# Two frozen row tiles of the first expert instead of one, and the ranking by later expert moved between steps

### What is the reference?

```python
m = mixer(x)                              # convolutions and a recurrence between two projections
x = layer_norm(ALPHA * x + m)             # 2080 tokens of 1024
g_idx = argmax(softmax(x @ w_router_group))          # 1 of 4 groups
top_v, top_i = top_k(e_logits_of_that_group, 2)      # 2 of its 4 experts
top_w = softmax(top_v) * g_gate
h = silu(x @ moe_w1[e]) * (x @ moe_w3[e]) * top_w    # for each of 16 experts, width 256
y = sum over the two experts of h @ moe_w2[e]
x = layer_norm(ALPHA * x + y)
```

### What does the change do?

A constant `FROZEN = 2` replaces the one reserved tile by two. The first places of expert 0 are then 256, both tiles are loaded without the plan, and both are transposed, split and multiplied by w1 and w3 ahead of step 0. `turn(0)` stands ahead of the last `counts` on TensorE. On VectorE the low parts of both tiles come before the weights' low parts, one of them between `places` and `plan_steps`. `later_experts` moves from before step 0 to the end of step 1 and includes the scan over tiles, `ranks` from step 0 to step 2, `slots` from 2 to 3, `records` from 3 to 4.

```diff
+FROZEN = 2
@@ reserve
-        dve.memset(self.start[:, 0:1], float(P))
-        self.then(dve, dve.tensor_scalar(self.run[:, 0:1], self.run[:, 0:1], float(P), None, ALU.max))
+        dve.memset(self.start[:, 0:1], float(FROZEN * P))
+        self.then(dve, dve.tensor_scalar(self.run[:, 0:1], self.run[:, 0:1], float(FROZEN * P), None, ALU.max))
@@ sync
+            sp.dma_start(xg[:, 1], xs_scr[P:2 * P, :]).then_inc(s_xg[1], 16)
+            for par in range(FROZEN):
+                sp.dma_start(gate[:, slot(par, 0)], g_scr[par * P:(par + 1) * P, :]).then_inc(s_g[par], 16)
             sp.wait_ge(s_plan, 1)
...
-            ahead = [load(1, 1), load(2, 0)]
+            ahead = load(2, 0)
             next_weights(sp, 1)
             sp.wait_ge(rt.s_gs, 16 * TOPK * NT)
-            load_gate(1, 1, 0, ahead[0])
-            load_gate(2, 0, 1, ahead[1])
+            load_gate(2, 0, 1, ahead)
@@ tensor: output, count_later, step
-                if early(s, 1):
-                    pe.wait_ge(s_tot2, 1)
...
-                pe.matmul(ps_o[1][:, 0:NT * NE], consts[:, C_TRI:C_TRI + P], of, start=True, stop=True)
-                pe.matmul(ps_o[0][:, 0:NT * NE], consts[:, C_ONE:C_ONE + P], of, start=True, stop=True).then_inc(s_cnt2, 1)
+                pe.matmul(line(below), consts[:, C_TRI:C_TRI + P], line(later), start=True, stop=False)
+                pe.matmul(line(below), ones, line(tot2), start=False, stop=True)
+                pe.matmul(total, ones, inc2[:, :, NT - 1], start=True, stop=True).then_inc(s_cnt2, 1)
...
-                if early(s, 1):
-                    count_later()
-                else:
+                if not early(s, 1):
                     output(s - 1, ...)
...
-                if left:
+                if left and not early(s, 1):
                     hidden(s + 1, ...)
+                if isinstance(s, int) and s == 1:
+                    count_later()
@@ tensor: ahead of the steps
-            rt.counts(pe, LAST, ps_c, squares[:, 1], squares[:, 2])
-            turn(0, 0, 0, squares[:, 0])
...
+            turn(0, 0, 0, squares[:, 0])
+            rt.counts(pe, LAST, ps_c, squares[:, 1], squares[:, 2])
             pe.wait_ge(ew.s_13hi, 2)
-            first_part(xt_hi, w13_hi, s_xhi, 1)
+            first_part(0, xt_hi, w13_hi, s_xhi, 1)
+            turn(1, 1, 0, squares[:, 0])
+            first_part(0, xt_lo, w13_hi, s_xlo, 1)
+            first_part(1, xt_hi, w13_hi, s_xhi, 2)
...
-            first_part(xt_lo, w13_hi, s_xlo, 1)
-            first_part(xt_hi, w13_lo, s_13lo, 2).then_inc(s_h, 1)
-            turn(1, 1, 0)
+            first_part(1, xt_lo, w13_hi, s_xlo, 2)
+            for s in range(FROZEN):
+                first_part(s, xt_hi, w13_lo, s_13lo, 2).then_inc(s_h, 1)
@@ vector
             def step(s, par, h, left, tiles):
                 if early(s, 1):
                     hidden(0, 0, 0)
-                    x_lo(1, 1)
-                    ranks()
                     dve.wait_ge(s_hid, 1)
                     return
...
                     ew.lo2(dve, expert + 1, at)
+                if isinstance(s, int) and s == 1:
+                    later_experts()
                 if isinstance(s, int) and s == 2:
+                    ranks()
+                if isinstance(s, int) and s == 3:
                     slots()
-                if isinstance(s, int) and s == 3:
+                if isinstance(s, int) and s == 4:
                     records()
-                if isinstance(s, int) and s == 4:
                     needed()
...
             rt.places(dve, LAST, ps_c)
+            x_lo(0, 0)
             dve.wait_ge(s_con, 16)
             plan_steps()
-            x_lo(0, 0)
+            x_lo(1, 1)
+            copy_plan()
             ew.lo13(dve, 0, first)
             ew.lo2(dve, 0, first)
-            later_experts()
```

More of the change, by code:

```diff
@@ L63 @@
 STORED, OFILL = 7, 8
+FROZEN = 2
 PLAN = 2 * ((STEPS - NT) // 2 + FTAIL)
-FILLS = 2 + 2 * NE + STEPS - STORED
+FILLS = 2 * FROZEN + 2 * NE + STEPS - STORED
 GROUPED = [(t, 2) for t in range(0, NT - 3, 2)] + [(NT - 3, 1), (NT - 2, 2)]
@@ L420, in mix_scalar @@
         act.wait_ge(s_zero, 1)
-        act.dma_start(xs_scr[P:2 * P, :], zero).then_inc(s_zo, 16)
-        act.dma_start(g_scr[P:2 * P, :], zero[:, 0:1]).then_inc(s_zo, 16)
+        for i in range(1, 1 + FROZEN):
+            act.dma_start(xs_scr[i * P:(i + 1) * P, :], zero).then_inc(s_zo, 16)
+            act.dma_start(g_scr[i * P:(i + 1) * P, :], zero[:, 0:1]).then_inc(s_zo, 16)
         for i in range(STORED + (NCH - 2) * OFILL, STEPS - NE):
@@ L1173, in moe_phase @@
         part = lambda i, n, e: v[i][:, n * NT * NE:(n + 1) * NT * NE].rearrange("p (a b) -> p a b", b=e)
-        tot2, inc2, later, big = part(0, 0, NT), part(0, 1, NT), part(1, 0, NE), part(1, 1, NE)
+        tot2, inc2, later, big = part(0, 0, NT), part(0, 1, NT), part(1, 0, NT), part(1, 1, NE)
         fcol = v[0][:, 2 * NT * NE:2 * NT * NE + 4 * NT].rearrange("p (a b) -> p a b", a=4)
@@ L1191, in moe_phase @@
         ps_c = ctx.enter_context(nc.psum_tensor("ps_cnt2", [P, 512], F32))
+        below, total = ps_c[:, 0:NT * NE].rearrange("p (e t) -> p e t", t=NT), ps_c[:, NT * NE:(NT + 1) * NE]
         s_con, s_vals, s_pp, s_plan = sem("s_con"), sem("s_vals"), sem("s_pp"), sem("s_plan")
@@ L1200, in moe_phase @@
         s_st = [sem(f"s_st{i}") for i in range(2)]
-        s_later, s_cnt2, s_tot2, s_need, s_row, s_pairs = (
-            sem(n) for n in ("s_later", "s_cnt2", "s_tot2", "s_need", "s_row", "s_pairs"))
+        s_later, s_cnt2, s_need, s_row, s_pairs = (
+            sem(n) for n in ("s_later", "s_cnt2", "s_need", "s_row", "s_pairs"))
         s_rec, s_put, s_fin, s_idf, s_eps = (sem(n) for n in ("s_rec", "s_put", "s_finin", "s_idf", "s_eps"))
@@ L1330, in _ @@
             sp.dma_start(consts[:, 0:NCONST], consts_in).then_inc(s_con, 16)
-            sp.dma_start(gate[:, slot(0, 0)], g_scr[0:P, :]).then_inc(s_g[0], 16)
+            sp.dma_start(xg[:, 1], xs_scr[P:2 * P, :]).then_inc(s_xg[1], 16)
+            for par in range(FROZEN):
+                sp.dma_start(gate[:, slot(par, 0)], g_scr[par * P:(par + 1) * P, :]).then_inc(s_g[par], 16)
             sp.wait_ge(s_plan, 1)
@@ L1449, in count_later @@
                 pe.wait_ge(s_later, 1)
-                of = later.rearrange("p t e -> p (t e)")
-                pe.matmul(ps_o[1][:, 0:NT * NE], consts[:, C_TRI:C_TRI + P], of, start=True, stop=True)
-                pe.matmul(ps_o[0][:, 0:NT * NE], consts[:, C_ONE:C_ONE + P], of, start=True, stop=True).then_inc(s_cnt2, 1)
+                pe.wait_ge(s_plan, 1)
+                line, ones = (lambda t: t.rearrange("p e t -> p (e t)")), consts[:, C_ONE:C_ONE + P]
+                pe.matmul(line(below), consts[:, C_TRI:C_TRI + P], line(later), start=True, stop=False)
+                pe.matmul(line(below), ones, line(tot2), start=False, stop=True)
+                pe.matmul(total, ones, inc2[:, :, NT - 1], start=True, stop=True).then_inc(s_cnt2, 1)
             def hidden(s, par, expert):
@@ L1482, in step, with first_part @@
                     turn(s + 2, par, h + 1)
-                if left:
+                if left and not early(s, 1):
                     hidden(s + 1, 1 - par, pe.value_load(plan[0:1, 0, bass.ds(s + 1, 1)], min_val=0, max_val=NE - 1))
-            rt.counts(pe, LAST, ps_c, squares[:, 1], squares[:, 2])
-            turn(0, 0, 0, squares[:, 0])
-            def first_part(x, w, there, count):
+                if isinstance(s, int) and s == 1:
+                    count_later()
+            def first_part(s, x, w, there, count):
                 pe.wait_ge(there, count)
                 for k in range(KT):
-                    mm = pe.matmul(ps_h[0][:], x[:, 0, k], w[:, first, k].rearrange("p o n -> p (o n)"),
+                    mm = pe.matmul(ps_h[s][:], x[:, s, k], w[:, first, k].rearrange("p o n -> p (o n)"),
                                    start=(there is s_xhi and k == 0), stop=(there is s_13lo and k == KT - 1))
                 return mm
+            turn(0, 0, 0, squares[:, 0])
+            rt.counts(pe, LAST, ps_c, squares[:, 1], squares[:, 2])
             pe.wait_ge(ew.s_13hi, 2)
-            first_part(xt_hi, w13_hi, s_xhi, 1)
+            first_part(0, xt_hi, w13_hi, s_xhi, 1)
+            turn(1, 1, 0, squares[:, 0])
+            first_part(0, xt_lo, w13_hi, s_xlo, 1)
+            first_part(1, xt_hi, w13_hi, s_xhi, 2)
             pe.wait_ge(s_con, 16)
@@ L1542, in step @@
                     act.activation(sil[:], ps_h[0][:, 0:FE], ACT.Silu).then_inc(s_sil, 1)
-                    x_hi(1, 1)
-                    residual(1, 1, 0)
                     act.wait_ge(s_sil, 1)
@@ L1571, in _ @@
             rt.gate_exp(act, LAST)
+            x_hi(0, 0)
             act.wait_ge(rt.s_exp, LAST + 1)
             act.activation(idle[:], rt.gex[:, 0, 0:1], ACT.Silu)
-            x_hi(0, 0)
             ew.hi2(act, 0, first)
-            residual(0, 0, 0)
+            x_hi(1, 1)
```

(47 more changed lines are left out.)

### What does the profiler show before the change?

The page is one execution under the profiler, slowest core; times in us unless marked ns, Lnnn a source line. Parts: engine busy times, 40 slices in busy tenths (PEclk is TensorE's granted clock), DMA queues, the critical chain, the costliest instruction groups (busy, mean ns, idle before and its releaser), DMA issues. The chain is left out here.

```text
span 1221.8 us, 20871 instructions
## 1 busy us (share of the span) xinstructions
PE 1127.9 (92%) x5734; PEld 998.6 (82%) x5735; DVE 808.8 (66%) x1530; ACT 538.7 (44%) x703; POOL 188.0 (15%) x189
## 2 busy tenths in 40 slices
PE   6999999999999999999999985899998999999970
PEld 6999999999999999788888864677887887777750
DVE  5666455464346556667777766866755798888884
ACT  4465344443344444323222224444544676656530
POOL 1000000000001001002223313315001033221322
PEclk9999999999999999999999997899998999999995
DMA  5331597768776444524444228676766789788563
GB/s 184 124 105 57 134 138 131 76 155 98 92 83 217 189 159 152 197 69 139 149 161 172 105 63 273 234 267 208 265 230 245 271 309 356 292 294 294 192 223 137
DMA packets 86989, 221.08 MB, mean 181 GB/s; under 512 B 18992, under 2 KB 45648, under 8 KB 80656
## 3 DMA queue, kind: packets, MB, share of 16 engines
q1 hardware_dynamic: 57824, 129.90, 32.3%
q0 software_dynamic: 18160, 59.53, 14.6%
q10 hardware_dynamic: 10944, 30.95, 13.5%
HBM read 133.75 MB, written 86.58 MB: 180 GB/s over the span
## 5 line engine op out<-in xcount | busy, mean ns | idle before, releaser
L1462 PE MATMUL ps_h<-x_hi,xt_hi 128*128 x320 | 128.6, 402 | 2.7 <-issue 1.8
L1462 PE MATMUL ps_h<-x_hi,xt_lo 128*128 x320 | 125.0, 391 | 0.0
L1462 PE MATMUL ps_h<-w_lo,xt_hi 128*128 x320 | 124.9, 390 | 0.0
L287 PE MATMUL ps_vb_c<-x_hi,w_hi 128*128 (+1 forms) x320 | 114.6, 358 | 10.6 <-DVE x_lo L461 10.6
L287 PE MATMUL ps_vb_c<-x_hi,w_lo 128*128 (+1 forms) x320 | 113.9, 356 | 0.0
L287 PE MATMUL ps_vb_c<-x_lo,w_hi 128*128 (+1 forms) x320 | 113.2, 354 | 0.0
L287 PE MATMUL ps_va_b<-x_hi,w_lo 128*128 (+1 forms) x320 | 112.7, 352 | 0.0
L287 PE MATMUL ps_va_b<-x_hi,w_hi 128*128 (+1 forms) x320 | 112.6, 352 | 0.0
L287 PE MATMUL ps_va_b<-x_lo,w_hi 128*128 (+1 forms) x320 | 111.8, 349 | 0.0
L1119 DVE TENSOR_TENSOR w_lo<-x_hi_p,x_hi 128x2048 f32 (+1 forms) x32 | 73.1, 2286 | 7.3 <-ACT x_hi L1114 5.6
L476 DVE SCALAR_TENSOR_TENSOR xc<-vb,par,xc 128x416 f32<-128x416 f32 (+1 forms) x60 | 39.1, 652 | 56.1 <-ACT xc L348 52.3
(11 more groups left out here) (356 smaller groups left out, 2656.1 us busy)
## 6 DMA issues: line engine op xcount, KB each, us to landing
x_hi_p<-in_w SPq DMA_DIRECT2D x48, 1024.0 KB, 5.1
o_scr<-x_raw ACTq DMA_DIRECT2D x42, 512.0 KB
w_lo_p<-xs_scr SPq DMA_DIRECT2D x41, 512.0 KB
o_scr<-w_lo_p SPq DMA_DIRECT2D x41, 512.0 KB
w_raw<-in_w_in POOLq DMA_DIRECT2D x19, 512.0 KB, 3.7
xs_scr<-x_raw ACTq DMA_DIRECT2D x17, 512.0 KB
x_raw<-in_x_t SPq DMA_DIRECT2D x20, 416.0 KB, 3.4
x_hi_p<-y_scr SPq DMA_DIRECT2D x16, 512.0 KB, 4.1
```

The source lines that it names most:

```text
L287: mm = pe.matmul(ps[i][:, 0:CHUNK], w[:, i, k], x[:, k, bass.ds(c * CHUNK, CHUNK)], start=(k == 0 and n == 0), stop=(k == KT - 1 and n == 2))
L1462: mm = pe.matmul(ps_h[par][:], x[:, par, k], w[:, bass.ds(at, 1), k].rearrange("p o n -> p (o n)"), start=(k == 0 and n == 0), stop=(k == ...
```

### How long did it take before?

| before | value |
|---|---|
| timed runs, median | 1213.25 us |
| the profiled execution: its own time, which is its span | 1221.8 us |
| TensorE matmuls busy | 1127.9 us (92%) |
| VectorE busy | 808.8 us (66%) |
| ScalarE busy | 538.7 us (44%) |
| GpSimd busy | 188.0 us (15%) |
| granted TensorE clock, 749 to 762 us | 0.50 |
| the same, 762 to 766, 766 to 770, 770 to 774 us | 0.88, 0.55, 0.60 |
| the same, 774 to 806 us | 1.00 |
| TensorE matmuls busy, 749 to 754 us | 0.00 of 5.00 us |
| TensorE matmuls busy, 754 to 774 us | 14.28 of 20.00 us |

### What happened to the run time?

The kernel now needs 0.66% more time.

The change makes the kernel slower by two thirds of a per cent: 1221.41 us (median of four runs, 1221.34 to 1222.73) beside 1214.28 us (four runs of the kernel before, 1211.74 to 1216.63), ratio 1.0066 with a 95% interval of 1.0049 to 1.0084. The difference is 7.1 us.

The account below looks back on a forecast made before the run. It took VectorE's chain as the bound up to 784 us, and a TensorE nearly without idle time from there. Its terms, -5.4 +3.5 +1.5 +3 = +2.6 us, led to 1215.5 us, range 1207 to 1222.

Parts of the forecast that it names:

- the likeliest class: For the whole kernel's time: within 0.5% of the kernel before, given a chance of 0.67.
- slower by over 0.5%: For the whole kernel's time: slower than the kernel before by more than 0.5%, given a chance of 0.20.
- +3 us for the ranking at the end of step 1: VectorE's step 1, already splitting weights: seven added operations of 272 columns, near 0.44 us each, add 3 us.
- The terms up to output 0, -5.4 +3.5 +1.5: Before step 0's w2 multiplication: 24 matmuls removed, -5.4 us; counts later, +3.5 us; extra waits, +1.5 us.
- the sum for the steps, +2.6 us: Whole forecast sum: -5.4, +3.5, +1.5 for extra waits and +3 for VectorE's added operations give +2.6 us.
- TensorE reaches output 0 four to five us earlier at best: TensorE before step 0's w2 multiplication: one `hidden` and the ranking leave the path, at best four to five us earlier.
- Tile 0's transpose ahead of the counts makes them 3.5 us later: TensorE's last counts: tile 0's rows land at 756.5, `turn(0)` takes 1.97 us, so counts fall from 754.97 to 758.5.
- The split of the next expert's weights: After step 0's gated product: the next expert's weights are fetched later by as much as that product, 3 to 6 us.
- The gated product of step 1 stays where it is: VectorE's step 1: the product stands behind the next expert's first low part, so it stays near 787, from 787.4 before.
- Seven operations at the end of step 1, 3 us: VectorE behind step 1's gated product: seven operations, 3 us in all, move ht_lo 1 from 793.4 to about 796.
- Step 3 gets a task about 1 us longer: VectorE's step 3, which splits weights too: one small task is changed for another of about 1 us more.
- The number of steps stays: Steps of the whole kernel: their number is unchanged, as expert 0 already fills a third tile.

### Why was the prediction right in its direction and too small?

The main cause of the measured outcome, stated outright: the change moves `later_experts`, 3.5 us of VectorE, from before step 0 to the end of step 1, in which VectorE already splits expert 1's weights and has no idle time. Moving the ranking alone, with one reserved tile, made the kernel slower by a ratio of 1.0063 (1.0034 to 1.0091), as much as the whole change (1.0066); with this one task put into step 0 and all else of the change kept, the ratio was 1.0034 (1.0001 to 1.0068) and the eighth output, the multiplication by w2 of step 7, came at the same time as before. By time alone this kernel and the change are not clearly apart; it is the trace that shows them apart, with the eighth output at 112.0 us where three traces of the change's steps have 113.6 to 116.3. Putting the whole ranking back ahead of step 0 and into it is no cure, with a ratio of 1.0065: with step 1's products with w1 and w3 (`hidden(1)`) done ahead, nothing is left for TensorE to do beside it, and it waits 4.70 us ahead of output 0, the multiplication by w2 of step 0. A second cause is likely and its size is open: a pair of zero stores that the second tile needs, issued by ScalarE in the first part. Four such pairs alone cost 9.5 us (ratio 1.0078, 1.0062 to 1.0093), a quarter of which is 2.4 us; one pair alone gave a ratio of 1.0021 (0.9996 to 1.0046), and in four traces of five it is seen to cost TensorE 0.5 us.

In what follows, times are counted from the last combining of the router's logits, and means are of three traces of the change's steps and of four of the steps of before.

- *The time, 1215.5 us with a range of 1207 to 1222, most likely within 0.5%.* Measured 1221.41 us, beside 1214.28 for the kernel before: +7.1 us against +2.3 us. The range held the time, the likeliest class did not; slower by over 0.5% had been given 0.20.
- *The step that failed: +3 us for the ranking at the end of step 1.* The moved ranking alone cost 7.7 us by time and 7.6 us at the eighth output in its trace. In the change, 8.5 us were lost from output 0 to the eighth output. The +3 was the price of seven operations; the sum had nothing for TensorE's wait for step 1's gated product and the half clock behind it, nor for the longer task in step 3, though the prediction named the product's fixed place and that task.
- *The terms up to output 0, -5.4 +3.5 +1.5, a gain of 0.4 us.* Mis-sized the other way: output 0 came 5.1 us earlier in the mean. So the sum for the steps, +2.6 us where +3.4 were measured, came near by luck: two errors of about five microseconds cancel.
- *The sum had no term for the first part.* It was all from the stretch behind the routing. The diff adds two stores to ScalarE's stream, in the middle of a stretch in which every engine feeds the next, and the prediction says nothing of them or of the 1.4 us that ScalarE takes to issue them. TensorE's busy time between 145 and 165 us fell from 19.05 to 18.53 us with one pair and to 14.21 us with four. The Trainium skill, page "DMA: Bandwidth & Descriptors", section "Issuing engine by pattern", puts simple loads and stores on the sync engine. No run here issues these stores from there.
- *TensorE reaches output 0 four to five us earlier at best.* It did, 34.0 instead of 39.1 us in the means. So the tile's work was taken out of the path as foreseen.
- *Tile 0's transpose ahead of the counts makes them 3.5 us later.* Mis-sized. The prediction took tile 0's rows to land 10.3 us behind the combining; in the profiled run of the change they were there at 9.0 us, and the counts started at 11.2 instead of 9.7 us in the means, 1.5 us later. The weights' low part came 2.5 us later (22.4 instead of 19.9 us in the means), not 5 to 7, and step 0's gated product 2.0 us later (30.6 instead of 28.6), not 3 to 6. The split of the next expert's weights, which was to come later by as much, began 2.0 us earlier (37.7 instead of 39.7).
- *The gated product of step 1 stays where it is, as it stands behind expert 1's weights.* Nearly right: 39.9 instead of 41.9 us in the means. This is what turns the five us won at output 0 into an idle TensorE: 3.48 us of waiting for that product, and then 5 us at a mean clock of 0.66.
- *Seven operations at the end of step 1, 3 us, move ht_lo 1, the low part that step 1's output needs, from 793.4 to 796.* Right in kind and size: 3.5 us, ht_lo 1 from 47.1 and 48.2 us in two traces of before to 50.5 us.
- *Step 3 gets a task about 1 us longer.* Near: from output 2 to output 3 the change takes 14.2 us and the kernel before 12.8. But it was left out of the sum.
- *The number of steps stays.* Right, there are still 41 loads of rows and 41 stores of results.
- *Neither this idle time nor the clock behind it was priced.* Each design with two tiles has TensorE idle for 3 to 5 us somewhere (3.48 in the change, 4.70 with the ranking put back, 3.60 with `later_experts` in step 0), and in each of these three traces the clock drops behind it: output 0 took 5.5 us with the ranking put back (4.70 us of idle time before it), and 3.0 us at full clock in the change.

The sum by what was measured is 3.4 us in the steps and 0.5 to 2.4 us for the stores, 3.9 to 5.8 us. The two measurements of the change's ratio allow 6.0 to 10.2 us and 4.5 to 10.9 us, so that even 5.8 lies just below the first and within the second. Whether the 1.3 us or more that are left of 7.1 are chance or a third cause stays open. It stays open too what issuing the two stores later in the change is worth (ratio 1.0054 instead of 1.0062, with an interval of 0.0024 either way).

### What carries over to other kernels?

Work that fills a gap of one engine often had a partner on another engine: find what ran beside it before it is moved, since here VectorE's ranking was hidden behind the very matmuls that were taken away. A task that moves must go to a step in which its engine has idle time, and that is read for each step, not from the engine's 66% share. And count what a design needs elsewhere: issuing a DMA takes time in the stream of the engine that does it, here 1.4 us of ScalarE's for each pair of zero stores.

### What did the runs show of the hardware that had not been expected?

- Issuing costs the issuer: with four added pairs, each added 512 KB store took ScalarE's queue 0.83 to 0.88 us and each added 0.5 KB store 0.47 or 0.48 us. A thousandth of the bytes costs half of the time. The 512 KB store ahead of them took 0.41 us, so that its place counts as well.
- Near the end of the routing one GpSimd scatter of gates (the last in the change, the last but one in the kernel before) took 7.72 and 7.62 us to issue, where its neighbours took 0.85 to 0.97; each time it ran while VectorE split the weights, from two inputs in SBUF, for 6.7 us without a break. The timeline of GpSimd of after:

```profile
762.45 0.86 POOL L792 DMA_INDIRECT g_scr<-r_wts,r_sli  x1 [0.31 <-issue]
763.62 7.72 POOL L792 DMA_INDIRECT g_scr<-r_wts,r_sli  x1 [0.30 <-issue]
```

The Trainium skill, page "SBUF — State Buffer", section "SBUF: two separate sides", says that a VectorE operation with two inputs in SBUF and a GpSimd operation that reads SBUF exclude each other for the length of the instruction. The trace fits it for this scatter, which reads its indices from SBUF, but the scatter was held over three such operations and not for one. This scatter sets the time of the gates of step 2, which were not late here.
- The first part of the change ended at 741 us in one trace and at 768 us in another, on a slower chip; on one chip, two kernels with the same first part ended it at 745 and 754 us. A difference of 7 us could not be seen in the spans of two traces, and was seen only from a common instruction on.
